# A hybrid decoder step: order of the weight load, the row load and two sample splits in the gated stage

### Which function is being tuned?

```python
z = rmsnorm(x, g_mix_pre) @ w_in          # pool 512 | 3 x (q,k,v) | gate_pool 1024 | gate_attn 1024
pool_out = pool_mixer(z[..., :512], ...)
# per head group: o, lse; three groups are combined
wts = softmax(stack(lses)); attn = einsum('gbth,gbthc->bthc', wts, outs)
gates = sigmoid(z[..., GATE_OFF:] + b_gate)
merged = gates[..., :D] * (pool_out @ w_branch_pool) + gates[..., D:] * (attn @ w_branch_attn)
x = x + rmsnorm(merged @ w_out, g_mix_post)
...                                        # ConvFFN, states
```

### What was edited?

SyncE's `load_values` and `load_rows` become one function, so that in the loop the order is values, rows, gated weights instead of values, gated weights, rows: the weights of step j+1 are issued behind the wait for combination j-1. The high and the low split of the last sample's sum, which stood inside the last step (ScalarE: ahead of the wait for the combination's differences; VectorE: ahead of the last combination), are done after the last step. Nothing is added or removed.

```diff
--- before.py
+++ after.py
@@ -682,14 +682,11 @@
                 load_tw(q, 0, w_in[:, :, bass.ds(c * P, P)], KC)
                 load_tw(q + 1, 1, w_bp[:, :, bass.ds(c * P - GATE, P)], 4)
 
-            def load_values(n):
+            def load_rows(n):
 
                 for g in range(NG):
                     sp.wait_ge(s_pv, n * NG + (g + 1))
                     sp.dma_start(vt[g][:, 0, :] if g == 0 else vt[g][:, :, :], cached(1, g, n)).then_inc(sv_in[g], 16)
-
-            def load_rows(n):
-
                 sp.wait_ge(c_done, n + 1)
                 sp.dma_start(ct[:, :, :], os_[:, bass.ds(n * P, P), :].rearrange("g p c -> p g c")).then_inc(ct_in, 16)
             load_gated(GATE // P)
@@ -698,13 +695,10 @@
                 sp.wait_ge(ost_out[s], 16 * NG * NU // 4)
             sp.wait_ge(p_out_lo, 4)
             sp.wait_ge(p_nat, 1)
-            load_values(0)
             load_rows(0)
             with sp.Fori(1, KC - 1) as j:
-                load_values(j)
+                load_rows(j)
                 load_gated(j + (GATE // P + 1))
-                load_rows(j)
-            load_values(KC - 1)
             load_rows(KC - 1)
 
             def load_ga(i):
@@ -1656,13 +1650,12 @@
                 if j:
                     high_sample(j - 1)
                 split_tw(nxt[0], 1, nxt[1])
-                if last:
-                    high_sample(j)
 
                 act.wait_ge(c_diff, j + 1)
                 act.activation(ce[:, :, :], cd[:, :, :], ACT.Exp, scale=SCALE).then_inc(c_exp, 1)
             for j in range(KC):
                 gate(j, j == KC - 1)
+            high_sample(NB - 1)
 
 
             def gate_attn(j):
@@ -2218,9 +2211,8 @@
                 dve.wait_ge(ost_out[s], 16 * NG * NU // 4)
             for j in range(KC):
                 gated(j, j == KC - 1)
-                if j == KC - 1:
-                    low_sample(j)
                 combine(j)
+            low_sample(NB - 1)
 
 
             dve.wait_ge(s_sample, SAMPLE0 + NB)
```

### Where does the old version spend its time?

One profiled execution on the slowest core, in us unless ns is written; L12 is line 12 of the kernel. 1 busy time (PEld: TensorE's weight loads), 2 busy tenths in 40 slices (PEclk: granted clock), 3 DMA queues, 4 the chain that ended last, 5 costly groups with the idle time before them and its releaser, 6 DMA issues.

```text
span 1533.4 us, 25415 instructions
## 1 busy us (share of the span) xinstructions
PE 1482.7 (97%) x9528; PEld 1371.4 (89%) x9528; DVE 970.9 (63%) x1550; ACT 591.5 (39%) x1092; POOL 384.5 (25%) x335
## 2 busy tenths in 40 slices
PE   7999999999989979999989999999999999999997
PEld 7889999989989979988869999999999997888875
DVE  6575465557688842245568778777777775454644
ACT  7234132233233331134454444444445444353432
POOL 1124134241565600000063323333323320000000
PEclk9999999999999999999989999999999999999999
DMA  7234455451244341322116665666652248665571
GB/s 264 61 111 129 132 178 177 147 181 45 82 147 124 104 124 40 124 70 96 64 47 210 197 203 187 223 222 205 216 161 84 78 123 311 216 218 182 155 239 66
DMA packets 145783, 227.74 MB, mean 149 GB/s; under 512 B 14003, under 2 KB 116401, under 8 KB 144799
## 3 DMA queue, kind: packets, MB, share of 16 engines
q1 hardware_dynamic: 136679, 203.97, 41.7%
q0 software_dynamic: 8736, 22.08, 3.9%
q10 hardware_dynamic: 288, 0.59, 0.1%
HBM read 196.46 MB, written 74.34 MB: 177 GB/s over the span
## 4 chain that ended last, share of the span: by engine, by line
PE 89%; DVE 6%; DMA 2%; ACT 2%; issue 1%; SPq 0%; ACTq 0%; DVEq 0%
PE PS L1358 29%; PE PS L1184 16%; PE PS L1424 14%; PE PS L1079 9%; PE PS L1317 6%; PE PS L1060 4%; PE PS L1136 2%; PE PS L1108 1%; PE PS L1419 1%; PE PS L1122 1%; PE PS L1287 1%; PE PS L1041 1%; DMA as_stage<-acts 1%; PE PS L1092 1%; PE PS L1032 1%
## 5 line engine op out<-in xcount | busy, mean ns | idle before, releaser
L1358 PE MATMUL PS<-h_lo,wr_hi 128*128 128x264 f32 x1056 | 216.5, 285 | 0.0
L1358 PEld LDWEIGHTS PS<-h_lo,wr_hi 128*128 128x128 f32 x1056 | 165.2, 190 | 0.0
L2393 DVE TENSOR_TENSOR wd_lo<-wd_stage,wd_hi 128x1024 fp32r<-128x1024 f32 x66 | 80.8, 1224 | 118.8 <-ACT as_hi L1807 118.4
L1358 PE MATMUL PS<-t_hi,wr_hi 128*128 128x264 f32 x704 | 149.6, 292 | 5.2 <-DVE cext L2406 2.5
L1358 PE MATMUL PS<-h_hi,wr_hi 128*128 128x264 f32 x704 | 145.4, 288 | 0.7 <-DVE cext L2421 0.5
L1358 PE MATMUL PS<-t_hi,wr_lo 128*128 128x264 f32 x704 | 145.4, 286 | 0.0
L1806 ACT ACTIVATE wd_hi<-wd_stage 128x1024 fp32r<-128x1024 f32 x66 | 69.8, 1057 | 131.6 <-PE PS L1424 76.6
L1358 PEld LDWEIGHTS PS<-t_hi,wr_hi 128*128 128x128 f32 x704 | 110.6, 190 | 6.9 <-issue 3.7
L1358 PEld LDWEIGHTS PS<-h_hi,wr_hi 128*128 128x128 f32 x704 | 108.7, 189 | 3.8 <-DVE wr_lo L2345 0.7
L1184 PE MATMUL PS<-hT_hi,tw_hi 128*128 128x352 f32 x480 | 106.6, 331 | 4.9 <-DVE tw_lo L2065 4.5
L1358 PEld LDWEIGHTS PS<-t_hi,wr_lo 128*128 128x128 f32 x704 | 110.6, 190 | 0.0
(11 more groups left out here) (319 smaller groups left out, 3564.1 us busy)
## 6 DMA issues: line engine op xcount, KB each, us to landing
wd_stage<-in_ffn_w_down SPq DMA_DIRECT2D x66, 512.0 KB, 3.6
tw_stage<-in_ffn_w_up SPq DMA_DIRECT2D x88, 256.0 KB, 4.8
out_k_s<-in_cache_k_w SPq DMA_DIRECT2D x8, 2044.0 KB
out_v_s<-in_cache_v_w SPq DMA_DIRECT2D x8, 2044.0 KB
qb<-zs SPq DMA_DIRECT2D x24, 512.0 KB, 5.3
acts<-cact POOLq DMA_DIRECT2D x22, 528.0 KB, 9.6
tw_stage<-in_w_in SPq DMA_DIRECT2D x20, 512.0 KB, 5.4
as_stage<-acts SPq DMA_DIRECT2D x44, 192.0 KB, 4.0
```

The costliest lines, as they stand in the source:

```text
L1358: last = pe.matmul(PS[:, bank + b, 0:BH], w[slot][:, k, :], x[:, k, b * BH:(b + 1) * BH], start=(k == 0 and j == 0), stop=(k == HK - 1 and ...
L2393: dve.tensor_tensor(wd_lo[slot][:, :], wd_stage[slot][:, :], wd_hi[slot][:, :].bitcast(F32), ALU.subtract)
```

### How long did it take before?

| | |
|---|---|
| time, median of 3 runs | 1536.07 us (1535.12 to 1537.89) |
| profiled execution: its time, its span | 1535.12 us, 1533.4 us |
| TensorE matmul busy | 1482.7 us, 97% |
| VectorE busy | 970.9 us, 63% |
| ScalarE busy | 591.5 us, 39% |
| GpSimd busy | 384.5 us, 25% |
| chain that ended last | PE 89%, DVE 6%, DMA 2%, ACT 2% |
| mean granted TensorE clock | 0.989 |

### Did it help?

Slower: a run takes 2.5% more time than it did.

| | before | after |
|---|---|---|
| time, median | 1536.98 us | 1576.01 us |
| ratio to before, 95% interval | | 1.0252, 1.0234 to 1.0270 |
| span of the profiled execution | 1533.4 us | 1574.5 us |
| mean granted TensorE clock | 0.989 | 0.977 |
| chain that ended last | PE 89%, DVE 6%, DMA 2%, ACT 2% | PE 83%, DVE 9%, DMA 3%, ACT 3%, issue 2% |

Slower by 39.0 us, with the same 25,415 instructions.

The account below looks back on a forecast made before the run. TensorE was taken to bound the gated stage before, at 18.3 us a step, and the new loop to set 25.5 us after. The sum 1536 + 43 was rounded down to 1577 us, between 1562 and 1591.

Parts of the forecast that it names:

- The weights come late: Gated stage loop: from combination's end through load and splits to gate product finished, 13.5 us, against 14.0 us behind combination 6.
- The combination grows from 10.5 to some 12 us: VectorE's combination in the new loop: GpSimd's products for a sample cover it more fully, about 12 us against 10.5.
- A step of 25.5 us: Gated stage: a step takes 25.5 us instead of 18.3, six weight loads affected, 6 x 7.2 = 43 us.
- The later split of the last sample: Last sample's split, moved behind the last step: makes TensorE wait some 2 us longer, an estimate.
- The lower clock behind each pause: TensorE in the gated stage: its lower clock after pauses costs nothing more, as TensorE is then off the path.
- The strongest way to end not slower: Combinations escape GpSimd's products, need 4 us; loop of 17.5 us hides, time 1538 us; chances 0.03 the same, 0.01 faster.

### Why was the prediction right?

The forecast was 1577 us, in a range of 1562 to 1591; measured were 1576.01 us against 1536.98 before (ratio 1.0252, 1.0234 to 1.0270). The main cause, now shown: SyncE issues in program order, and the change puts the weights of step j+1 behind its wait for combination j-1 (a combination is VectorE's merging of the three attention groups for 128 prompt tokens). That closes a loop of combination, load, splits, product with the gate and next combination, 24.7 us a turn where TensorE needs 18.3, six times: 38.3 of the 41.1 us between the two spans. With the new load order and none of the moved splits the kernel took 1573.75 us, ratio 1.0251 (1.0234 to 1.0269), the whole loss; with a second buffer for the rows, which moves the wait one combination back and leaves the order of the queue as it is, it took 1536.16 us, ratio 1.0004 (0.9994 to 1.0015).

Step by step:

- *The weights come late, and the price can be read where the kernel before already loads behind a combination, at the end of the stage.* Right. There the product with the gate was finished 14.0 us after the combination's end, less 0.5 for a narrower tile: 13.5 forecast, 13.0 measured. The first split of the weights started 5.5 us after the end instead of the 6.0 of that place, and from there to the end of the product it took 7.5 us instead of 8.0: the narrower tile gave its 0.5, and an earlier start another 0.5 that was not forecast.
- *The combination grows from 10.5 to some 12 us, as the sample split that releases GpSimd now comes just ahead of the product with the gate.* Right in mechanism, 11.7 us measured. In the step from 480.16 to 504.81 us GpSimd's products ran from 491.53 to 502.40 and the combination from 493.07. The kernel before has one such case: there GpSimd's products for a sample start at 491.40, beside the product with the gate, and the combination behind takes 11.8 us (492.56 to 504.40). With GpSimd's instructions cut to a sixteenth of their elements the combination took 4.2 us, the loop hid under TensorE's step, and the kernel with the new order took 1523.48 us against 1521.67 us with the old one and the same cut. So the loss needs both the late load and GpSimd's work beside the combination: the late load without GpSimd's work costs 1.8 us, and GpSimd's work without the late load adds 0.7 us to the six steps (109.9 against 109.2). It isn't free elsewhere: with the old order it costs 14.8 us of the whole time, and in the traces combination 0 ends 14.0 us later with it.
- *A step of 25.5 us, six times 7.2 = 43 us.* Over by 0.8 us a step, 4.9 us in all: 24.7 us and 38.3 us measured. The two terms above were each too large by 0.3 to 0.5 us, and a loop multiplies such errors by its turns. The total came closer than that by luck: the written sum, 1536 + 43, leaves out its own 2 us for the late split (with them 1581 us) and was rounded down to 1577 for a smaller overlap, a guess at the right size.
- *The later split of the last sample costs some 2 us.* Too large. With this move alone the kernel took 1535.48 us, ratio 1.0004 (0.9994 to 1.0013). In single traces it shows 0.2 us with the old load order and 1.4 us with the new one.
- *The lower clock behind each pause costs nothing more.* Right, and it was tested. The clock did fall: behind a pause of 4.5 us TensorE's granted clock was 0.50 from 489 to 492 us. In the six steps the matmuls took 117.2 us instead of 108.7 at a granted clock of 0.89 instead of 0.97, but in time in which TensorE would have been idle: with a third of the products with the w_branch_pool tiles left out, its waits grew from 33.9 to 46.0 us, the step stayed 24.6 us and the ratio was 1.0258 (1.0240 to 1.0275) against the 1.0252 of the whole change.
- *The strongest way to end not slower: the combinations slip out from under GpSimd and need 4 us, and the loop hides.* It didn't happen, as GpSimd is released inside the same loop, just ahead of the combination. The figures in it were sound: once GpSimd was cut the combination took 4.2 us, and the kernel lost 1.8 us.

1.3 us of the difference of the spans lie between the end of combination 6 and the first turned attention tile, and 1.5 us behind it, where the change touches nothing. The latter were not explained: with the load order alone that remainder was as in the kernel before within 0.2 us (968.1 and 967.9 us).

### What carries over to other kernels?

A load that stands behind a semaphore wait in its issuing engine's program waits for it, whether or not it needs to. Before a load is moved behind a wait, write out the loop that this closes, from the end of what is waited for, through the load and all that hangs on it, back to the same point; if it is shorter than the bound engine's step it is nearly free (17.1 against 18.2 us cost 1.8 us in all here), and if it is longer the difference is paid in every turn. A second buffer of the thing waited for can break the loop at the same order of issue.

### What did the runs show of the hardware that was not expected?

In these rows the cost of a small VectorE instruction beside GpSimd depends on its inputs. A combination with GpSimd at work, and one instruction of the last combination, from the timelines of VectorE and GpSimd after the change:

```profile
498.05 1.90 POOL L937 TENSOR_TENSOR vt<-vt,sPT 128x1024 f32<-128x1024 f32 x1
498.14 1.82 DVE L2197 TENSOR_TENSOR ctot<-cwt 128x4 f32<-128x4 f32 x1
500.00 0.16 DVE L2198 TENSOR_TENSOR ctot<-ctot,cwt 128x4 f32<-128x4 f32 x1
500.02 2.38 POOL L940 TENSOR_TENSOR sacc<-sacc,vt 128x1024 f32<-128x1024 f32 x1
500.19 0.18 DVE L2199 RECIPROCAL ctot<-ctot 128x4 f32<-128x4 f32 x1
500.40 2.03 DVE L2200 TENSOR_TENSOR cwt<-ce,ctot 128x12 f32<-128x12 f32 x1
...
594.46 0.17 DVE L2197 TENSOR_TENSOR ctot<-cwt 128x4 f32<-128x4 f32 x1
```

The same sum of 4 elements a partition took 1.82 us beside GpSimd, ending with GpSimd's product (499.96 and 499.95), and 0.17 us when GpSimd was done (last row). The reciprocal at 500.19, with one input, took 0.18 us although it began inside GpSimd's sum of 500.02 to 502.40; the product with two inputs right behind it ended at 502.43, with GpSimd's sum. The Trainium skill, page "SBUF — State Buffer", section "Who interferes with whom", says that a VectorE instruction with two SBUF inputs contends with a GpSimd instruction that reads SBUF, that the ports they share are an exclusive lock, and that a VectorE instruction with at most one SBUF input, outside the two-port modes, doesn't contend; these rows agree with it.

ScalarE's order lies in the loop. The sigmoid of step j, whose products TensorE had finished at 479.01 us, stands behind the high split that waits for the load, so it began 2.4 us after that split (488.03 against 485.67, a table load between them). The high split of the sample stands behind the sigmoid, and VectorE, done with the weights' low split at 487.98, waited 2.18 us for it, until 490.16. TensorE, which needs the sigmoid's banks, started at 489.32, but it is off the loop. The Trainium skill, page "TensorE: Matmul & The Clock Gate", section "Architectural detail: the array is 16× 32×32, not 1× 128×128", calls the queues of ScalarE and VectorE strictly first in, first out; the rows agree. By these rows the sigmoid put ahead of the split would save up to some 2 us a turn, an estimate; it was not tried.
